# Queries and keys with the contraction outermost, and 16 modulation rows moved behind the attention loop

**Profiler page.** The page is one execution under the profiler, slowest core; times in us unless marked ns, Lnnn a source line. Parts: engine busy times, 40 slices in busy tenths (PEclk is TensorE's granted clock), DMA queues, the critical chain, the costliest instruction groups (busy, mean ns, idle before and its releaser), DMA issues.

```text
span 3756.1 us, 71853 instructions
## 1 busy us (share of the span) xinstructions
PE 3535.3 (94%) x27438; PEld 3378.2 (90%) x27438; DVE 2528.3 (67%) x4250; ACT 1734.2 (46%) x3141; POOL 116.6 (3%) x209
## 2 busy tenths in 40 slices
PE   1799999989999999999999999999988999999998
PEld 0799888988999999999999999889746899999998
DVE  7886432888757787878787888632266576766554
ACT  0542211454955454545454445632245565555443
POOL 0000000000200000000000000000000000000000
PEclk8899999999999999999999999999999999999999
DMA  9886775753666768676777777432210455555554
GB/s 411 340 331 254 280 275 221 265 181 135 222 250 225 300 239 314 238 300 249 285 265 288 263 289 269 171 105 97 82 53 23 157 191 191 196 194 183 175 179 146
DMA packets 118189, 829.33 MB, mean 221 GB/s; under 512 B 13105, under 2 KB 13233, under 8 KB 26801
## 3 DMA queue, kind: packets, MB, share of 16 engines
q1 hardware_dynamic: 88416, 619.20, 45.3%
q0 software_dynamic: 29520, 206.58, 14.4%
HBM read 806.86 MB, written 16.78 MB: 219 GB/s over the span
## 4 chain that ended last, share of the span: by engine, by line
PE 86%; DVE 5%; DMA 5%; ACT 3%; issue 1%; SPq 0%; POOL 0%; DVEq 0%; ACTq 0%
PE ps L1053 23%; PE ps L1054 23%; PE ps L1055 22%; PE ps L1028 9%; DMA arena<-in_ada 2%; ACT arena L549 2%; PE ps L1115 1%; PE ps L1117 1%; PE ps L1118 1%; DMA ring<-in_peer_down 1%; PE ps L1086 1%; DMA gates_scratch<-arena 1%; PE ps L1405 1%; PE ps L1042 0%; DVE ring_low L1552 0%
## 5 line engine op out<-in xcount | busy, mean ns | idle before, releaser
L549 ACT ACTIVATE w_parts<-ring 128x512 fp32r<-128x512 f32 x1288 | 801.3, 634 | 970.6 <-PE ps L1055 736.7
L1055 PE MATMUL ps<-x_high,ring_low 128*128 128x256 f32 (+1 forms) x4192 | 1182.8, 282 | 0.0
L1552 DVE TENSOR_TENSOR ring_low<-ring,w_parts 128x512 fp32r<-128x512 f32 x1288 | 836.6, 689 | 443.2 <-ACT w_parts L549 406.3
L1053 PE MATMUL ps<-x_high,w_parts 128*128 128x256 f32 (+1 forms) x2784 | 795.3, 286 | 82.2 <-DVE ring_low L1552 63.7
L1055 PEld LDWEIGHTS ps<-x_high,ring_low 128*128 128x128 f32 x4192 | 791.5, 189 | 7.8
L1054 PE MATMUL ps<-x_low,w_parts 128*128 128x256 f32 (+1 forms) x2784 | 792.9, 285 | 0.0
L1053 PEld LDWEIGHTS ps<-x_high,w_parts 128*128 128x128 f32 x2784 | 526.8, 189 | 91.8 <-DVE ring_low L1552 64.1
L1054 PEld LDWEIGHTS ps<-x_low,w_parts 128*128 128x128 f32 x2784 | 526.9, 189 | 8.2
L1552 DVE TENSOR_TENSOR ring_low<-ring,w_parts_ff 128x512 fp32r<-128x512 f32 (+1 forms) x544 | 357.7, 675 | 223.2 <-ACT w_parts_ff L549 217.3
L1053 PE MATMUL ps<-at_high,w_parts 128*128 128x256 f32 x1792 | 497.2, 277 | 0.0
L1055 PE MATMUL ps<-at_high,ring_low 128*128 128x256 f32 x1792 | 494.8, 276 | 0.0
(11 more groups left out here) (251 smaller groups left out, 5832.0 us busy)
## 6 DMA issues: line engine op xcount, KB each, us to landing
ada<-in_ada POOLq DMA_DIRECT2D x160, 1024.0 KB, 6.9
ring<-in_peer_down SPq DMA_DIRECT2D x128, 1024.0 KB, 4.9
ring<-in_peer_up SPq DMA_DIRECT2D x128, 1024.0 KB, 5.2
ring<-in_w_in SPq DMA_DIRECT2D x102, 1024.0 KB, 5.5
ring<-in_w_up SPq DMA_DIRECT2D x88, 1024.0 KB, 4.8
ring<-in_w_down SPq DMA_DIRECT2D x64, 704.0 KB, 4.0
arena<-in_ada SPq DMA_DIRECT2D x32, 1024.0 KB, 19.4
ring<-in_w_out SPq DMA_DIRECT2D x16, 1024.0 KB, 4.8
```

Of the source, the lines that this page charges most:

```text
L549: return nc.scalar.activation(*a, **k)
L1053: mm(to, w_high, high(k), start=(k == 0), stop=False)
L1055: ins = mm(to, w_low, high(k), start=False, stop=(k == k_all - 1))
L1552: vv.tensor_tensor(ring_low[:, slot, cols], ring[:, slot, cols], parts[:, m, 0:w].bitcast(F32), ALU.subtract).then_inc(lo_ready, 1)
```

**Old kernel.**

| what | value |
|---|---|
| the profiled execution's own time | 3757.86 us |
| span in the trace | 3756.1 us |
| TensorE, VectorE, ScalarE busy | 94%, 67%, 46% |
| 0 to 50 us: VectorE busy, DMA | 34.23 us, 401 GB/s |
| 50 to 94 us: TensorE busy, VectorE busy, DMA | 9.83 us, 34.35 us, 421 GB/s |
| 130 to 150 us: TensorE busy, VectorE busy, DMA | 20.00 us, 17.14 us, 391 GB/s |
| a row's load from issue to landing, after 330 us | 5.0 / 7.1 / 14.9 us (least, median, most) |
| branch products, from one to the next | 1.73 us |

**Computes.**

```python
mod = jax.nn.silu(c) @ ada_w[layer] + ada_b[layer]      # 6 * 2048 values
shift1, scale1, gate1, shift2, scale2, gate2 = jnp.split(mod[:, None, :], 6, axis=-1)
xn = rms_norm(h, norm1_g[layer]) * (1.0 + scale1) + shift1
proj = xn @ w_in[layer]                                 # q, k, v, pool, two gates
q, k, v = ...                                           # 12 heads of 128 each
attn = dilated_mixture_attention(rope(q), rope(k), v)
merged = gate_a * (attn @ w_attn_branch[layer]) + gate_b * (pool @ w_pool_branch[layer])
h = h + gate1 * (merged @ w_out[layer])
```

**Change tried.** The columns of the first sixteen query and key tiles are stored by chunk of the contraction: a load brings one chunk of 128 input features for 2048 outputs. TensorE takes chunk after chunk and sums all sixteen tiles in the eight banks of PSUM (two tiles a bank). The norm no longer waits for all 32 rows: x is scaled by the root first, and each chunk gets its gain and shift when its pair of rows (shift and scale of that chunk) is there, three pairs ahead; the rows pass four buffers. The last eight tiles run as before, with one further row each: 8 rows instead of 24 beside these tiles. The rows from 40 on (before: from 56 on) are done from the value stage on.

```diff
+WIDE_QK = 16
+ROWS_AHEAD = 3
-        ada0 = [room(16 + 8 * j, D) for j in range(8)]
+        ada0 = [room(16 + 8 * j, D) for j in range(4)]
...
 # SyncE: loads
+            def rows(k):
+                for j in range(2):
+                    r = 2 * k + j
+                    if r >= 4:
+                        sp.wait_ge(a0_used, r - 3)
+                    sp.dma_start(ada0[r % 4], A["ada"][16 * j + k]).then_inc(a0_slot[r % 4], 16)
+            rows(0)
+            sp.dma_start(hT[:], A["x"]).then_inc(x_in, 16)
...
+            rows(1)
+            for k in range(KC):
+                load(k, A["w_in"][k], None if k < RING else k + 1 - RING)
+                if k + 2 < KC:
+                    rows(k + 2)
...
 # GpSimd: the other rows
-            pool_e.wait_ge(a0_used, 24)
+            pool_e.wait_ge(a0_used, 32)
...
 # ScalarE
+            def x_chunk(k):
+                act.wait_ge(a0_used, 2 * k + 2)
+                ch.tick(act_fn(coef[:, k:k + 1], mod1[:, 16 + k:17 + k], ACT.Identity, scale=vc("norm1_g")[:, k:k + 1],
+                               bias=coef_f[:, k:k + 1]))
+                ch.link(act_fn(mod1[:, k:k + 1], mod1[:, k:k + 1], ACT.Identity, bias=vc("ada_b")[:, k:k + 1]))
+                act.wait_ge(scaled_x, k // 4 + 1)
+                ch.link(act_fn(X[:, k, :], X[:, k, :], ACT.Identity, scale=coef[:, k:k + 1], bias=mod1[:, k:k + 1]))
+                act_fn(XH1[:, k, :], X[:, k, :], ACT.Copy).then_inc(x1_high, 1)
+            for k in range(KC):
+                x_chunk(k)
+                tile_in("qk", 0, 0, k)
+                high(W1, "qk", 0, 0, k, k % RING, fresh=(k < 2))
+            def bank_out(b):
+                act.wait_ge(acc_full, WIDE_QK)
+                act_fn(qk[:, 2 * b:2 * b + 2, :], ps[:, b, :].rearrange("p (a c) -> p a c", a=2), ACT.Copy)\
+                    .then_inc(acc_free, 2)
...
 # TensorE
+            for k in range(KC):
+                pe.wait_ge(x1_ready, k + 1)
+                for j in range(PIECES):
+                    pe.wait_ge(lo_ready, 16 + SPLIT["qk"] + PIECES * k + j + 1)
+                    for t in range(PB):
+                        u = PB * j + t
+                        to, cols = ps[:, u // 2, (u % 2) * T:(u % 2 + 1) * T], slice(t * P, (t + 1) * P)
...
+                        mm(to, w_high, XH1[:, k, :], start=(k == 0 and u % 2 == 0), stop=False, skip_group_check=True)
+                        mm(to, w_high, XL1[:, k, :], start=False, stop=False, skip_group_check=True)
+                        ins = mm(to, w_low, XH1[:, k, :], start=False, stop=(k == KC - 1), skip_group_check=True)
+                    ins.then_inc(piece_used if j < PIECES - 1 else acc_full, 1)
+            for u in range(WIDE_QK, 24):
+                pe.wait_ge(acc_free, BANKS + 2 * (u - WIDE_QK + 1) if u < WIDE_QK + BANKS else u + 1)
+                split_tile("qk", 0, 0, u, ps[:, u % BANKS, 0:T], W1, lambda k: XH1[:, k, :], lambda k: XL1[:, k, :])
...
 # VectorE
-            with dve.Fori(0, 3) as i:
-                ch.enter(i, 1)
-                for u in range(8):
-                    low(W1, i * (U * PIECES) + (SPLIT["qk"] + PIECES * u + 1), u, u % RING)
-                    ada_row(u % 2, i * 64 + 16 * (u // 2 + 1), cb[:, 0, :], modt[:, u:u + 1])
...
+            for k in range(ROWS_AHEAD):
+                rows(k)
...
+            for k in range(KC):
+                dve.wait_ge(x1_high, k + 1)
+                vv.tensor_tensor(XL1[:, k, :], X[:, k, :], XH1[:, k, :].bitcast(F32), ALU.subtract)\
+                    .then_inc(x1_ready, 1)
+                low(W1, SPLIT["qk"] + PIECES * k + 1, k, k % RING)
+                if k + ROWS_AHEAD < KC:
+                    rows(k + ROWS_AHEAD)
...
+            for u in range(WIDE_QK, 24):
+                low(W1, SPLIT["qk"] + PIECES * u + 1, u, u % RING)
+                ada_static(16 + u, mod1[:, 16 + u:17 + u])
...
-            at = 56
+            at = 40
```

More of the change, by code:

```diff
@@ L351, in build_program @@
         c_silu = sem("c_silu")
-        a0_slot = [sem(f"a0_slot{j}") for j in range(8)]
+        a0_slot = [sem(f"a0_slot{j}") for j in range(4)]
+        gain_ready = sem("gain_ready")
+        scaled_x = sem("scaled_x")
+        x1_high = sem("x1_high")
+        x1_ready = sem("x1_ready")
         a0_used = sem("a0_used")
@@ L433, in _ @@
             sp.dma_start(cb[:, 0, :], A["c"]).then_inc(c_in, 16)
[L434 to L444, removed]
+            def rows(k):
[6 more added lines that the diff above has]
+            sp.dma_start(hT[:], A["x"]).then_inc(x_in, 16)
+            sp.dma_start(cst("ones"), A["const"][:, CONST["ones"][0]:]).then_inc(const_in, 16)
+            sp.dma_start(vec[:], A["vec"]).then_inc(const_in, 16)
+            rows(1)
[3 more added lines that the diff above has]
+                    rows(k + 2)
             sp.dma_start(const[:, 0:CONST["ones"][0]], A["const"][:, 0:CONST["ones"][0]]).then_inc(tables_in, 16)
             sp.dma_start(mixw, A["pool_mix"]).then_inc(tables_in, 16)
-            with sp.Fori(0, 72 // RING - 1) as i:
+            with sp.Fori(0, (72 - WIDE_QK) // RING) as i:
                 for u in range(RING):
-                    load(u, A["w_in"][i * RING + (RING + u)], i * RING + (u + 1))
+                    load(u, A["w_in"][i * RING + (WIDE_QK + u)], i * RING + (WIDE_QK + u + 1 - RING))
             for t in range(8):
@@ L614, in _ @@
             act.wait_ge(x_in, 16)
[L615 to L629, removed]
+            for b in range(4):
+                act_fn(X[:, 4 * b:4 * b + 4, :], hT[:, 4 * b:4 * b + 4, :], ACT.Square).then_inc(squared, 1)
@@ new lines, in _ @@
+            act.wait_ge(var_ready, 1)
+            act_fn(rs[:, 0:T], rs[:, 0:T], ACT.Sqrt).then_inc(std_ready, 1)
+            act.wait_ge(gain_ready, 1)
+            def x_chunk(k):
[6 more added lines that the diff above has]
+                act_fn(XH1[:, k, :], X[:, k, :], ACT.Copy).then_inc(x1_high, 1)
@@ new lines, in _ @@
+            for k in range(KC):
[6 more added lines that the diff above has]
+                    .then_inc(acc_free, 2)
+            tile_in("qk", 0, 0, 16)
+            high(W1, "qk", 0, 0, 16, 0)
+            for b in range(4):
+                bank_out(b)
@@ L631, in v_out @@
+            tile_in("qk", 0, 0, 17)
+            high(W1, "qk", 0, 0, 17, 1)
+            for b in range(4, 8):
+                bank_out(b)
+            for u in range(WIDE_QK, 24):
+                tile_in("qk", 0, 0, u + 2)
+                high(W1, "qk", 0, 0, u + 2, (u + 2) % RING)
+                act.wait_ge(acc_full, u + 1)
+                act_fn(qk[:, u, :], ps[:, u % BANKS, 0:T], ACT.Copy).then_inc(acc_free, 1)
             def v_out(m):
@@ L1123, in _ @@
             norm_sum("a1", X, KC)
[L1124 to L1129, removed]
+            pe.wait_ge(var_ready, 1)
+            for k in range(KC):
[5 more added lines that the diff above has]
+                        to, cols = ps[:, u // 2, (u % 2) * T:(u % 2 + 1) * T], slice(t * P, (t + 1) * P)
+                        w_high = W1[:, (PIECES * k + j) % DEEP, cols]
+                        w_low = ring_low[:, k % RING, u * P:(u + 1) * P]
+                        mm(to, w_high, XH1[:, k, :], start=(k == 0 and u % 2 == 0), stop=False, skip_group_check=True)
[5 more added lines that the diff above has]
+                split_tile("qk", 0, 0, u, ps[:, u % BANKS, 0:T], W1, lambda k: XH1[:, k, :], lambda k: XL1[:, k, :])
             pe.wait_ge(acc_free, BANKS + OUTS["v"])
@@ L1562, in _ @@
             dve.wait_ge(c_silu, 1)
[L1563 to L1570, removed]
@@ L1571, in _ @@
-            norm("a1", hT, X, coef)
-            lows(X, XH1, XL1, 0)
-            with dve.Fori(0, 3) as i:
-                ch.enter(i, 1)
-                for u in range(8):
-                    low(W1, i * (U * PIECES) + (SPLIT["qk"] + PIECES * u + 1), u, u % RING)
-                    ada_row(u % 2, i * 64 + 16 * (u // 2 + 1), cb[:, 0, :], modt[:, u:u + 1])
-                dve.wait_ge(a_free, i * 8 + (2 + 8))
-                ch.link(vv.tensor_copy(mod1[:, bass.ds(i * 8 + 32, 8)], modt[:, 0:8]))
@@ L1582, in _, with rows @@
-            ch.leave(3)
+            def rows(k):
+                for j in range(2):
+                    r = 2 * k + j
+                    dve.wait_ge(a0_slot[r % 4], 16 * (r // 4 + 1))
+                    vv.tensor_tensor_reduce(ada0[r % 4], ada0[r % 4], cb[:, 0, :], 1.0, 0.0, ALU.mult, ALU.add,
+                                            mod1[:, 16 * j + k:16 * j + k + 1]).then_inc(a0_used, 1)
+            for k in range(ROWS_AHEAD):
+                rows(k)
+                if k == 0:
+                    dve.wait_ge(const_in, 32)
+                    vv.scalar_tensor_tensor(coef_f, vc("ada_b")[:, 16:32], 1.0, vc("norm1_g"), ALU.add, ALU.mult)\
+                        .then_inc(gain_ready, 1)
@@ new lines, in _ @@
+            dve.wait_ge(summed, 1)
```

(17 more changed lines are left out.)

**Effect.** Change in run time: -0.35%.

The changed kernel takes 3744.23 us (median of 16 runs, 3742.24 to 3753.76) against 3758.74 for the kernel before: a ratio of 0.9965 with a 95% interval of 0.9959 to 0.9972, about 13 us faster by the ratio and 14.5 us by the medians. The forecast was 3763 us, no change beyond 0.2%, with a range of 3748 to 3784 us.

What follows compares the result with a forecast made beforehand. Bound by DMA and modulation rows until the first query/key tile; with the change, VectorE paces TensorE's start. 3758 - 43 (start) + 48 (late rows) = 3763 us, no change beyond 0.2%; range 3748 to 3784 us.

Steps and rivals of the forecast that it cites:

- a gain at the start: Query and key tiles: TensorE starts after three pairs of rows and the norm; all queries and keys stand 42 to 45 us earlier.
- time lost behind the attention loop: Before the branch products: 18 rows instead of 2 precede VectorE's evictions; 46 us of TensorE standing still plus 2.
- VectorE's price of one of the sixteen chunks: Query and key chunks: two row products of 2.29, four low parts of 0.69, one of x, about 7.9 us.
- The other price of a chunk: Loads of the chunks: 3 MB each at 401 GB/s, needing a little less than VectorE's about 7.9 us.
- Start and end of this stretch: Query and key stage: chunk 0 at about 40 us, last three chunks end at about 160, eight ordinary tiles at about 206.
- VectorE paces the chunks: Query and key chunks: once TensorE can start, VectorE sets the pace at about 7.9 us a chunk.
- The mechanism of the loss: Late rows behind the attention loop: two buffers bind them to their loads, 5.7 us release to landing, 2.3 us work.
- five at 5.5 and eleven at 4.1 us: Spacing of the 16 moved rows before the branch products, putting the last row at about 650 us.
- TensorE's stop: At the branch products: TensorE fills four banks and stands still from 607 to 652 us, put at 46 us.
- The slow restart: After TensorE's stop at the branch products: 2 us for a slow clock.

**Why the prediction was wrong.**

The main cause of the measured outcome: with the contraction outermost and the norm done chunk by chunk, TensorE starts its query and key tiles at 40 us instead of 116, beside the loads of the modulation rows instead of behind them, and ends them 54.1 us earlier (195.69 against 249.82 us); of this, 43.2 us are given back at the branch products, where VectorE waits for the loads of the 16 moved rows, TensorE stands still for 41.04 us and then restarts at the lower clock. What is left, 10.9 us in the two traces, is most of the 13 us by which the kernel is faster.

Point by point:

- The forecast had the right two terms: a gain at the start, and the same order of time lost behind the attention loop. Both were off, and to the same side. The gain was put at 43 us and was 54; the loss was put at 48 us and was 43. Two large terms that nearly cancel left 3763 us instead of 3744, and the sign of the sum hung on their errors.
- The step that failed is VectorE's price of one of the sixteen chunks (two row products, four low parts of weights, one low part of x), "about 7.9 us". It was 7.17 us, and thirteen chunks with rows make 9.5 us of the 11 that were missing. The 7.9 us were added up from mean durations: two products of 2.29 us and four low parts of 0.69 make 7.34, which leaves 0.56 for the low part of x. On the chain of the changed kernel a product takes 2.20 us, four low parts 2.41 and the low part of x 0.34 (its record is 0.43 long): an instruction starts before the record of the one ahead of it ends. The Trainium skill, in "VectorE: DVE Perf Modes", section "The DRAIN you can't avoid", says that the next instruction starts when the pipeline of the one ahead has emptied, and earlier than that if it is not held; the trace agrees, with 2.21 us from one product to the next at a duration of 2.29. The timeline of the kernel before already had this number, in two products that started at 557.23 and 559.44 us:

```profile
557.23 2.28 DVE L1479 CUSTOM_DVE_ANT_0 ada<-ada,cb 128x2048 f32<-128x2048 f32 x1
559.44 0.08 DVE L1479 DVE_READ_ACCUMULATOR2_ANT mod<- 128x1 f32 x1
559.44 2.29 DVE L1479 CUSTOM_DVE_ANT_0 ada<-ada,cb 128x2048 f32<-128x2048 f32 x1
```

- The other price of a chunk was too high as well. At the 401 GB/s of the first 50 us the 3 MB of a chunk take 7.8 us, so with VectorE's right price alone the loads would have paced the forecast's chunks, and it would hardly have moved. The changed kernel loaded 414 GB/s from 40 to 94 us and 421 from 94 to 130, which is 7.6 and 7.5 us for 3 MB. That its chunks nevertheless followed each other every 7.17 us is, as an estimate, due to what had been loaded ahead of the first chunk.
- Start and end of this stretch came as forecast: chunk 0 on VectorE at 39 us (40 forecast), 17.8 us from the last pair of rows to the last chunk on TensorE (17 forecast), 45 us for the eight ordinary tiles (46 forecast).
- That VectorE paces the chunks is half of the truth. With the first 32 row products cut to half their columns the kernel took 3743.34 us, and a chunk 7.47 us, paced by its loads at 420 GB/s. The two limits are within 0.3 us a chunk of each other, so a cheaper row product alone won no time that the runs show.
- The mechanism of the loss was right: two buffers, and a round trip from release to landing to product. The spacing of the 16 moved rows came to 4.28 us (68.4 us from the fifth row at 521.84 to the last at 590.26) where the forecast's five at 5.5 and eleven at 4.1 us make 4.54, so TensorE's stop was 41 us instead of 46 (the ends that the forecast gave, 607 and 652 us, make 45). It was not the rate of the DMA engines: from 571 to 593 us they moved 235 GB/s. The slow restart cost about 2 us, as the forecast had put it without naming a row.
- That it is mostly the loads that are paid for, and not the products, was shown by taking the loads away: with loads of 16 columns for the last 16 rows the stop was 19.50 us and the kernel took 3726.67 us; with no load of theirs to wait for and all products still done, 8.03 us and 3713.21 us. So 33 us of the stop went with the waits for these loads. The 8 us left are put down to the products themselves, 35.4 us against the 26.6 us that VectorE had to spare in the kernel before; that is an estimate and was not tested by a run.
- That the rows had been free in their old place was shown by moving them alone: the kernel before with only these 16 rows moved took 3804.95 us, 46.5 us more, and its query and key tiles ended at 249.97 us, as in the kernel before.

Open is why small loads beside the weight loads took as long as they did; it was only seen, not taken apart. Also, 1 of the 12 us between the two spans arises behind the branch products, where both kernels do the same work; it was not traced, and single runs of the changed kernel differ by more (3742.24 to 3753.76 us).

**What to carry to other kernels.**

Price a chain on one engine by the distance from one start to the next in the timeline, not by the sum of mean durations: here the difference was 9%, or 9.5 us over thirteen chunks, where the whole forecast was a change of 5 us. When a forecast is a difference of two large terms, say so in its range. And work moved out of a busy stretch goes where an engine's order lets it wait: rows that are free beside 24 tiles of weights cost 43 us in a burst through two buffers, in front of an eviction that TensorE needs; before moving such work, count the slack in front of the next eviction (here 22 us, and some 27 with the four banks that TensorE fills before it stops) against the round trip of a buffer.

**What the runs showed of the hardware.**

- A load of 1 MB by GpSimd's queue took at least 5.0 us from issue to landing, a median of 5.5 in the burst. The Trainium skill, in "DMA: Bandwidth & Descriptors", section "Anatomy of one DMA — SWDGE (gpsimd) path", gives a fixed 2.0 us and a rate of 436 GB/s, from which 4.4 us is an estimate for 1 MB; the trace lies above it. Loads of 16 columns took 1.8 us at the least, close to that fixed part, but beside the weight loads five of the sixteen held the chain up for 3.4 to 4.7 us each. Cutting these loads to 1/128 of their bytes shortened VectorE's waits in the burst only from 41.3 to 20.6 us.
- From 40 to 130 us, with halved row products, one core moved 420 GB/s for 90 us on end, and its DMA engines show no free share in that time (mean busy share 1.01).
- During the chunks TensorE pauses between one chunk and the next, yet its granted clock stayed at the higher of its two levels, 2.4 GHz: 1.00 from 94 to 130 us at 28.66 us busy of 36. After the stop of 41 us it did restart at the lower one, 1.2 GHz (0.50 from 593 to 597.5 us), and the first product took 3.8 us until its eviction, where the first of the kernel before took 2.1 at 1.00.
